# Eight attention score matmuls in one group instead of two, in a streaming encoder layer

### What does this kernel compute?

```python
# D_MODEL 1024, BATCH 8, SEQ 4096, 256 memory tokens, 4 heads of 64
def hybrid_layer(x, mem, pre_w, mem_norm_w, w_in, conv_w, pool_w, pool_scale, w_kv, w_out, post_w):
    h = rmsnorm(x, pre_w)
    proj = h @ w_in                                   # 1024 x 2816
    xc, bg, cg, gc, xp, gp, q, ga = jnp.split(proj, splits, axis=-1)
    y_conv = bg * short_conv_causal(cg * xc, conv_w)  # 384 channels, 3 taps
    y_pool = multiscale_pool(xp, pool_w, pool_scale)  # 384 channels
    y_att = memory_attention(q, rmsnorm(mem, mem_norm_w), w_kv)  # 256 channels
    y = jnp.concatenate([y_conv * silu(gc), y_pool * silu(gp), y_att * silu(ga)], axis=-1) @ w_out
    return x + rmsnorm(y, post_w)

def memory_attention(q, mem_n, w_kv):                 # the scores are the first einsum
    ...
    scores = jnp.einsum('bshd,bmhd->bhsm', qh, kh).astype(jnp.float32) * (HEAD_DIM ** -0.5)
    probs = jax.nn.softmax(scores, axis=-1).astype(q.dtype)
    out = jnp.einsum('bhsm,bmhd->bshd', probs, vh)
```

### Which lines change?

From the third pass on, the two groups of four score matmuls become one group of eight, which comes after the blocks xc0 and cg0. The eight need eight banks: six from the ring, and banks 6 and 7 for the fifth and sixth. The second output tile moves ahead of cg1, and `attn` behind it. ScalarE now norms the first output tile and reads xc0 before the exponentials; VectorE does the product of xc0 and cg0 between the scaling of the first output tile and its residual addition.

```diff
@@ stages
-        order += [("s", c, 0), ("in", "xc0", c), ("in", "xc1", c), ("s", c, 1), ("in", "xc2", c)]
-        order += [("in", "cg0", c), ("y", c - 1, 1), ("attn", c), ("in", "cg1", c), ("in", "cg2", c)]
+        order += [("in", "xc0", c), ("in", "cg0", c), ("scores", c), ("in", "xc1", c), ("in", "xc2", c)]
+        order += [("y", c - 1, 1), ("in", "cg1", c), ("attn", c), ("in", "cg2", c)]
@@ psum_plan
+    def take_at(name, b):
+        filled[b] += 1
+        read[b] += 1
         plan[name] = (b, filled[b], [freed[b]], (b, read[b]))
         freed[b] = (b, read[b])
...
+        elif s[0] == "scores":
+            for n in range(8):
+                name = ("s", s[1], (n // 4) * 4 + (n % 2) * 2 + (n // 2) % 2)
+                if n in (4, 5):
+                    take_at(name, n + 2)
+                else:
+                    take(name)
@@ tensor
+            def all_scores(c):
+                for p in range(2):
+                    read_out(("in", "q%d" % p, c))
+                for p in range(2):
+                    for mb in range(2):
+                        bs = [take(("s", c, 4 * p + 2 * i + mb)) for i in range(2)]
+                        for i in range(2):
+                            e.matmul(ps[:, bs[i], :], lhsT=kT[i * 64:(i + 1) * 64, p, mb * 128:(mb + 1) * 128],
+                                     rhs=qb[c % 2][i * 64:(i + 1) * 64, p, :], start=True, stop=True).then_inc(s_fill[bs[i]])
@@ scalar
+                post_norm(c - 1, 0)
+                conv_in(c, 0)
                 exps(c, 0)
-                conv_in(c, 0)
-                post_norm(c - 1, 0)
+                exps(c, 1)
                 conv_in(c, 1)
-                exps(c, 1)
                 conv_in(c, 2)
                 post_norm(c - 1, 1)
@@ vector (post is split: scaling of the tile, then residual() adds)
-                post(c - 1, 0)
+                post(c - 1, 0, split=True)
                 conv_u(c, 0)
+                residual(c - 1, 0)
                 post(c - 1, 1)
+                conv_u(c, 1)
                 attn_out(c)
-                conv_u(c, 1)
                 conv_u(c, 2)
```

More of the change, by code:

```diff
@@ L83, in take @@
         read[b] += reads
+        plan[name] = (b, filled[b], [freed[b]], (b, read[b]))
+        freed[b] = (b, read[b])
+    def take_at(name, b):
+        filled[b] += 1
+        read[b] += 1
         plan[name] = (b, filled[b], [freed[b]], (b, read[b]))
@@ L499, in _ @@
                     scores(s[1], s[2])
+                elif s[0] == "scores":
+                    all_scores(s[1])
                 elif s[0] == "attn":
@@ L914, in attn_out, with post @@
                     e.tensor_tensor(out=YT[c % 2][:, 6 + q, :], in0=R[q][:], in1=sga[c % 2][q][:], op=ALU.mult).then_inc(s_yta)
-            def post(c, i):
+            def post(c, i, split=False):
                 t = 4 * c + i
@@ L926, in post, with residual @@
                                        op0=ALU.mult, op1=ALU.mult).then_inc(s_read[b])
+                if not split:
+                    residual(c, i)
+            def residual(c, i):
                 read_out(("y", c, i))
```

### What does the profiler show before the change?

How to read it: one execution, slowest core, us unless ns; L and a number is a source line. 1 busy time by engine, 2 the same in 40 slices (tenths; PEclk the granted TensorE clock), 3 DMA queues, 4 the chain that set the end, 5 groups by cost and what they waited for, 6 DMA issues and landing times.

```text
span 475.4 us, 8272 instructions; the slowest of 8 cores (473.4 to 475.4 us)
## 1 busy us (share of the span) xinstructions
PE 456.9 (96%) x2413; PEld 210.4 (44%) x2413; DVE 332.6 (70%) x501; ACT 259.3 (55%) x513; POOL 34.8 (7%) x84
## 2 busy tenths in 40 slices
PE   2799999999999999999999999999999999999994
PEld 2544655444444444444444444444444444444442
DVE  3521388898888389854898468963998558852886
ACT  5544696665643665465554655456643733446343
POOL 4910010010000000000001000000001000000000
PEclk9989999999999999999999999999999999999999
DMA  7999999748118911981248511891139021511124
GB/s 219 228 159 207 164 189 235 223 78 233 45 45 201 320 56 66 201 265 45 90 106 239 187 45 45 168 311 53 71 85 224 21 90 44 153 69 46 44 90 177
DMA packets 44989, 65.86 MB, mean 139 GB/s; under 512 B 27801, under 2 KB 30994, under 8 KB 44946
## 3 DMA queue, kind: packets, MB, share of 16 engines
q1 hardware_dynamic: 39680, 56.40, 39.9%
q0 software_dynamic: 5216, 8.91, 12.3%
q10 hardware_dynamic: 50, 0.01, 0.0%
HBM read 51.16 MB, written 16.78 MB: 143 GB/s over the span
## 4 chain that ended last, share of the span: by engine, by line
PE 93%; DMA 4%; issue 0%; DVE 0%; DVEq 0%; ACT 0%; POOL 0%; ACTq 0%; POOLq 0%
PE ps_all L358 62%; PE ps_all L463 23%; DMA w_in_sb<-w_in 3%; PE ps_all L342 2%; PE ps_all L425 2%; PE ps_all L446 1%; DMA xin<-x 1%; PE ps_all L435 1%; PE ps_all L472 1%; PE ps_all L381 0%; PE ps_all L369 0%; PE ps_all L405 0%; PE ps_all L413 0%; DVE xT L816 0%; PE ps_all L319 0%
## 5 line engine op out<-in xcount | busy, mean ns | idle before, releaser
L358 PE MATMUL ps_all<-xT,w_in_sb 128*128 128x512 bf16 x1352 | 299.2, 379 | 0.2 <-DVE xT L816 0.2
L358 PEld LDWEIGHTS ps_all<-xT,w_in_sb 128*128 128x128 bf16 x1352 | 131.0, 99 | 162.4 <-issue 11.1
L463 PE MATMUL ps_all<-w_out_sb,YT 128*128 128x512 bf16 x496 | 111.5, 379 | 0.0
L924 DVE SCALAR_TENSOR_TENSOR tpost<-ps_all,rstd_y,postw_bc 128x1024 f32<-128x1024 f32 x28 | 35.9, 1282 | 61.9 <-ACT rstd_y L537 61.8
L463 PEld LDWEIGHTS ps_all<-w_out_sb,YT 128*128 128x128 bf16 x496 | 48.5, 98 | 58.5 <-issue 0.2
L529 ACT ACTIVATE junk<-ps_all 128x1024 bf16<-128x1024 f32 (+1 forms) x33 | 32.8, 993 | 59.8 <-PE ps_all L463 59.1
L863 DVE SCALAR_TENSOR_TENSOR sB<-sA,wcol 128x525 f32<-128x525 f32 (+1 forms) x48 | 36.5, 760 | 5.0
L929 DVE TENSOR_TENSOR xr<-tpost,xr 128x1024 f32<-128x1024 f32 x28 | 34.3, 1225 | 7.4 <-DVE tpost L924 5.0
L524 ACT ACTIVATE E<-ps_all 128x512 bf16<-128x512 f32 x64 | 33.1, 613 | 10.0 <-PE ps_all L425 10.0
L529 ACT ACTIVATE junk<-xin 128x1024 bf16<-128x1024 f32 x28 | 29.5, 1054 | 3.7 <-DMA xin<-x 2.4
L606 ACT ACTIVATE ta<-U,pcol 128x512 f32<-128x512 f32 x24 | 16.4, 713 | 26.4 <-DVE U L882 26.4
(11 more groups left out here) (98 smaller groups left out, 360.8 us busy)
## 6 DMA issues: line engine op xcount, KB each, us to landing
xr<-x SPq DMA_DIRECT2D x32, 512.0 KB, 12.1
xin<-x SPq DMA_DIRECT2D x28, 512.0 KB, 8.4
out<-xr SPq DMA_DIRECT2D x28, 512.0 KB, 2.7
w_in_sb<-w_in POOLq DMA_DIRECT2D x8, 288.0 KB, 41.4
w_in_sb<-w_in POOLq DMA_DIRECT2D x8, 224.0 KB, 16.9
w_in_sb<-w_in POOLq DMA_DIRECT2D x8, 192.0 KB, 22.6
out<-xin SPq DMA_DIRECT2D x3, 512.0 KB, 2.6
E<-w_kv POOLq DMA_DIRECT2D x1, 1024.0 KB, 36.2
```

Of the source, the lines that this page charges most:

```text
L358: ins = e.matmul(ps[:, b, :], lhsT=weights(name, kb), rhs=xT[c % 2][:, kb, :], start=(kb == 0), stop=(kb == KB - 1))
L463: ins = e.matmul(ps[:, b + half, :], lhsT=YT[c % 2][:, kb, i * 128:(i + 1) * 128], rhs=w_out_sb[:, kb, half * 512:(half + 1) * 512], start ...
L924: e.scalar_tensor_tensor(out=tpost[:].rearrange("p (a f) -> p a f", a=2), in0=ps[:, b:b + 2, :], scalar=rstd_y[:, i:i + 1], in1=postw_bc[: ...
```

### What were the times without the change?

| what | before |
| --- | --- |
| median of 3 runs | 477.05 us |
| the profiled execution: its time | 476.96 us |
| its span on the slowest core (core 7) | 475.4 us |
| spans of the 8 cores | 473.4 to 475.4 us |
| granted TensorE clock, mean of each core | 0.995 to 0.999 |
| TensorE busy | 456.9 us (96%) |
| VectorE busy | 332.6 us (70%) |
| ScalarE busy | 259.3 us (55%) |
| projection matmul 128x512, mean of one | 379 ns |
| score matmuls (64-row operands) | 64, median 376 ns |
| idle of TensorE just before score matmuls, ended by "issue" | 6.8 us, 16 times |

### Faster or slower?

Run time stayed within half a per cent, up by 0.15%.

The kernel with the change took 477.88 us (median of 22 runs), the kernel before beside it 476.73 us (median of 22). The ratio is 1.0015, with a 95% interval of 1.0008 to 1.0022: the change costs 0.4 to 1.0 us. Three executions near 570 us, in which one die ran at a lower granted clock (0.82 to 0.85), are in the median of the changed kernel and left out of the ratio, so the ratio is the figure to go by.

A forecast was written before the change was run, and what follows sets the result against it. TensorE was taken to set the time, busy for 96% of the span. One group fewer (-1.2 us) and the fourth pair's wait (+1.7 us) sum to +0.5 us: 477.5 us, from 476.3 to 478.5.

The forecast's parts named there:

- both terms: In each of six passes: one 64-row matmul group fewer saves 1.2 us in all, an added TensorE wait costs 1.7 us.
- second term: TensorE's added wait for the bank of cg0 at the fourth score pair: about 0.28 us, in six passes 1.7 us.
- every other bank's reader is ahead of TensorE: After the group of eight scores, the later order was claimed to keep every bank's reader ahead of TensorE.
- TensorE waits for nobody in the steady passes: From the first passes on, TensorE, busy for 96% of the span, waits for no other engine and sets the time.
- One switch less saves 0.20 us in a pass: Switching between full and 64-row matmuls costs about 0.09 + 0.11 us a group; one fewer in six passes saves 1.2 us.
- a faster end: Way to 475.9 us: a switch costs say 0.4 us, or the fourth pair's wait hides; faster by over 0.2% had chance 0.15.
- a wait that hides: Alternative at the fourth score pair: its wait hides in the pipeline, giving 475.9 us; faster by over 0.2% had chance 0.15.
- The fourth pair waits 0.28 us in a pass: At the last two scores: cg0's bank is free at 1.24 us, TensorE wants it at 0.96 us; 1.7 us in six passes.
- 0.07 us for the signal: Assumed time for the signal after VectorE's product of cg0, before its bank is free for the fourth score pair.
- The third pair does not wait for the output tile's banks: Third score pair: banks 6 and 7 are free at 3.8 us and wanted at about 4.2 us, so no wait.
- in time for cg0: After scaling the output tile, VectorE was claimed to be in time for the product of cg0.

### Why was the prediction right, and where it was off?

The forecast was 477.5 us, +0.5 us, most likely within 0.2%. The ratio came out at 1.0015 (1.0008 to 1.0022), that is +0.4 to +1.0 us, and the steady stretch of the trace at +0.93 us. The direction and the mechanism of both terms were right. The second term was sized too small, and one statement, that every other bank's reader is ahead of TensorE, held only because of the wait.

**The main cause.** TensorE sets the time, and the change trades a small saving in its queue for a larger wait. With eight scores in one group, the last two have to be written to the banks of the two blocks made just before. Counted from the start of cg0's last matmul, TensorE is ready for the last two scores at 0.96 us, but VectorE's product, which empties the bank of cg0, ends at 1.18 us, and they start at 1.32 us: 0.36 us late, in each of six passes. With the fourth pair (the last two scores) moved behind the next block, xc1, and all else as in the change, the steady stretch (from the output tile just ahead of xc0 in the third pass to the kernel's last output tile) went back to 315.53 us, that of the kernel before (316.46 us with the change), and the time to a ratio of 1.0003 (0.9993 to 1.0014).

**TensorE waits for nobody in the steady passes, so its queue is the time.** Right. The distances between starts add up: in pass 4 the way from the first score to the next block takes 1.34 us in the changed kernel and 0.97 us with the product and the first exponential cut short, where no bank is waited for. Six times the difference, 0.37 us, less the 1.27 us of the saved switches makes 0.95 us, and the steady stretch grew by 0.93 us.

**One switch less saves 0.20 us in a pass.** Right: with both waits of the group taken away (product and first exponential cut to 64 of 512 columns), the steady stretch was 1.27 us shorter than before, 0.21 us in a pass, and the ratio 0.9973 (0.9962 to 0.9983). The 0.42 us of idle that the profile lists ahead of each group was an argument for a faster end, and it is not the price. (The forecast gives 475.9 us for this way and for a wait that hides; its own terms give that for the hidden wait alone, and with a switch at 0.4 us, 477.05 - 2.4 + 1.7 = 476.3 us.) It is idle time of the weight loads (PEld), not of the matmuls, as the timeline of the changed kernel shows:

```profile
263.29 3.34 PEld L371 LDWEIGHTS ps_all<-xT,w_in_sb 128*128 128x128 bf16 x16
...
267.05 0.37 PEld L448 LDWEIGHTS ps_all<-qb,kT 64*128 64x128 bf16 x6 [0.42 <-issue]
```

The loads pause about 0.12 us anyway between loads (one of 0.10 us every 0.217 us), and in the steady stream they run 0.21 us ahead of their matmuls (263.29 and 263.50 us), a lead that is lost at a switch (both start at 267.05 us). The rest, 0.42 - 0.12 - 0.21 = 0.09 us, is what TensorE loses. The way out of the group costs about as much, so that the whole is 0.21 us. The Trainium skill, "TensorEngine Tiling (Array Packing)", Key Properties, says that a change of tiling mode drains TensorE. By that rule each way in and out of a group of 64-row matmuls costs time, and the trace agrees: 0.31 us between starts on the way in and 0.32 us on the way out, where 0.217 us is usual. The time is what the trace shows; the draining itself it doesn't.

**The fourth pair waits 0.28 us in a pass.** The mechanism was right, and this is the term that was mis-sized: it measured 0.36 us in the timeline, and (0.93 + 1.27) / 6 = 0.37 us from the stretches (+0.93 us with the wait, -1.27 us without it). The product started 0.49 us after cg0's last matmul and took 0.69 us, as forecast; but from its end to the start of the waiting matmul it was 0.14 us, where the forecast put 0.07 us for the signal, a number that no run shows. A row of the kernel before could have told it: in the start-up a matmul waits for VectorE, whose instruction ends at 36.05 + 1.26 = 37.31 us, and starts 0.14 us after that:

```profile
36.05 1.26 DVE L816 TENSOR_SCALAR xT<-ps_all,pcol 128x512 bf16<-128x512 bf16 x3
...
37.45 0.81 PE L358 MATMUL ps_all<-xT,w_in_sb 128*128 128x512 bf16 x3 [0.17 <-DVE xT L816]
```

Six times 0.37 us is 2.2 us of wait instead of 1.7 us, against 1.27 us saved instead of 1.2 us: that is the step from the forecast's +0.5 us to the stretch's +0.93 us.

**The third pair does not wait for the output tile's banks.** Right: the scaling ended 3.77 us after the tile's last matmul (3.8 us forecast), and the pair came at 4.19 us. That ScalarE now norms the tile ahead of the exponentials is probably what makes it hold; no run tested it alone.

**After that every bank's reader is ahead of TensorE.** True in the measured kernel, but only because the fourth pair's wait gives the reader time; as a statement on the order it was wrong. With the product cut short the first wait vanished, and a wait of the next block, xc1, for ScalarE's first exponential appeared, whose bank it takes: the stretch was then 0.18 us longer than before instead of 1.27 us shorter, (0.18 + 1.27) / 6 = 0.24 us in a pass (0.26 us in pass 4), which alone eats up the 0.21 us that the grouping saves. With that exponential cut short too, the wait was gone. The Trainium skill, "TensorEngine Tiling (Array Packing)", PSUM Bottleneck, warns that tiling speeds up TensorE and not the emptying of PSUM; this trace agrees, with pairs of scores every 0.217 us and an exponential of one bank every 0.5 us (4.03 us for eight).

**The split of the output tile's work on VectorE** was only taken as "in time for cg0" in the forecast. It carries much: with the residual addition of 1.22 us put back ahead of the product, the kernel took 493.03 us, a ratio of 1.0348 to the kernel before. In the third pass that addition also waits for its DMA, and with it TensorE.

### What carries over to other kernels?

When TensorE never waits, count a reorder by the distances between its starts, not by the idle that the profile lists. Before filling all PSUM banks at once, compare for each refilled bank the time from the last matmul into it to the end of its reader (here 0.49 + 0.69 + 0.14 = 1.32 us) with what TensorE has to do in between (0.96 us): one block of other work ahead of the last pair removed the wait here, at the price of the switch, so that nothing was lost or gained; a smaller group wasn't tried. And look behind the first wait for a second one with nearly the same time, as taking away the first shows only the difference between the two.

### What did the runs show of the hardware?

- From the end of a VectorE instruction to the start of the matmul that waited for it was 0.14 us here (267.92 to 268.06; with the residual first, 162.46 to 162.60), twice what had been assumed. From the end of ScalarE's first exponential to the start of the block that waited for its bank it was the same 0.14 us (267.31 + 0.60 = 267.91 to 268.05, with the product cut short).
- After 5.8 us without a matmul, the following 6.6 us ran at a granted clock of 0.56, and sixteen matmuls took 6.05 us instead of 3.46 us. Idle stretches of 1.3 and 1.7 us in the other passes of the same run left the clock at 1.00.
- Where TensorE waits for no DMA, the work between two fixed points of the steady part repeats to 0.01 us from core to core, in one execution of a kernel whose total time scatters by more than 1 us. With the residual first, where it waits for one, the same stretch took 329.87 to 330.99 us on the four cores whose records are whole at both ends. For a change that is worth 0.2%, such a stretch tells more than the timing.
